# First half of the MLP in token-major form, with the hidden values turned by transposes

**Profiler page.** One profiled execution on the slowest core, in us unless ns is written; L12 is line 12 of the kernel. 1 busy time (PEld: TensorE's weight loads), 2 busy tenths in 40 slices (PEclk: granted clock), 3 DMA queues, 4 the chain that ended last, 5 costly groups with the idle time before them and its releaser, 6 DMA issues.

```text
span 1917.7 us, 27093 instructions
## 1 busy us (share of the span) xinstructions
PE 1893.5 (99%) x9554; PEld 1601.4 (84%) x9554; DVE 1174.1 (61%) x1351; ACT 924.2 (48%) x1074; POOL 66.8 (3%) x105
## 2 busy tenths in 40 slices
PE   8999999999999999999999999999999999999997
PEld 7888888888888888888888888888888888888885
DVE  6645555565656888875555676556545655565674
ACT  5544444545445555564444564344434443444563
POOL 1010000000000100000000000100000000000010
PEclk9999999999999999999999999999999999999999
DMA  6665555665555555555565566555555565556553
GB/s 227 206 229 180 175 175 173 209 211 196 195 190 185 202 172 186 181 175 193 186 208 196 176 200 220 196 186 189 190 193 188 183 197 190 182 180 202 177 182 125
DMA packets 99949, 364.62 MB, mean 190 GB/s; under 512 B 11544, under 2 KB 11688, under 8 KB 99464
## 3 DMA queue, kind: packets, MB, share of 16 engines
q1 hardware_dynamic: 96624, 351.32, 55.1%
q0 software_dynamic: 2960, 12.36, 2.0%
q10 hardware_dynamic: 304, 0.12, 0.0%
HBM read 361.60 MB, written 3.70 MB: 190 GB/s over the span
## 4 chain that ended last, share of the span: by engine, by line
PE 90%; DVE 5%; ACT 2%; issue 2%; DMA 1%; DVEq 0%; SPq 0%; ACTq 0%
PE ps L1402 25%; PE ps L1422 17%; PE ps L1423 17%; PE ps L1424 17%; PE ps L1404 13%; DVE w_lo L678 1%; ACT w_hi L317 1%; DVE xs L875 1%; DMA w_raw<-w_stream 1%; PE ps L1578 0%; DVE rg L986 0%; DVE x_sq L725 0%; DVE x_tok L1276 0%; DVE z L989 0%; DVE act L995 0%
## 5 line engine op out<-in xcount | busy, mean ns | idle before, releaser
L678 DVE TENSOR_TENSOR w_lo<-w_raw,w_hi 128x1024 fp32r<-128x1024 f32 x662 | 820.1, 1245 | 596.1 <-ACT w_hi L317 593.1
L317 ACT ACTIVATE w_hi<-w_raw 128x1024 fp32r<-128x1024 f32 x662 | 693.5, 1057 | 701.7 <-PE ps L1424 483.0
L1402 PE MATMUL ps<-act,w_hi 128*128 128x512 f32 x2320 | 822.3, 399 | 0.9 <-DVE act L1121 0.9
L1404 PE MATMUL ps<-act,w_lo 128*128 128x256 f32 x2320 | 649.1, 280 | 0.0
L1422 PE MATMUL ps<-w_hi,act 128*128 128x512 f32 x1344 | 525.9, 391 | 1.9 <-DVE act L1121 1.5
L1402 PEld LDWEIGHTS ps<-act,w_hi 128*128 128x128 f32 x2320 | 435.7, 188 | 107.4 <-issue 2.3
L1423 PE MATMUL ps<-w_lo,act 128*128 128x512 f32 x1344 | 524.0, 390 | 0.0
L1424 PE MATMUL ps<-w_hi,act 128*128 128x512 f32 x1344 | 523.9, 390 | 0.0
L1404 PEld LDWEIGHTS ps<-act,w_lo 128*128 128x128 f32 x2320 | 437.6, 189 | 0.5
L1422 PEld LDWEIGHTS ps<-w_hi,act 128*128 128x128 f32 x1344 | 252.9, 188 | 56.3 <-DVE w_lo L678 2.0
L1424 PEld LDWEIGHTS ps<-w_hi,act 128*128 128x128 f32 x1344 | 252.8, 188 | 52.9
(11 more groups left out here) (217 smaller groups left out, 841.5 us busy)
## 6 DMA issues: line engine op xcount, KB each, us to landing
w_raw<-w_stream SPq DMA_DIRECT2D x662, 512.0 KB, 3.3
a_rows<-decay_rows POOLq DMA_DIRECT2D x8, 512.0 KB, 5.9
x_T<-x_in SPq DMA_DIRECT2D x4, 512.0 KB, 8.2
x_tok<-x_tok_in POOLq DMA_DIRECT2D x4, 512.0 KB, 5.7
out<-x_tok SPq DMA_DIRECT2D x3, 512.0 KB, 2.8
bias<-bias_rows POOLq DMA_DIRECT2D x8, 128.0 KB, 3.9
gain_mix<-gains_in POOLq DMA_DIRECT2D x1, 1024.0 KB, 7.4
gain_mlp<-gains_in POOLq DMA_DIRECT2D x1, 1024.0 KB, 6.8
```

The source lines that it names most:

```text
L317: act.activation(whi[:, s, :], raw[:, s, :], ACT.Copy).then_inc(hi_ready, 1)
L678: dve.tensor_tensor(wlo[:, s, :], raw[:, s, :], whi[:, s, :], ALU.subtract)\
L1402: pe.matmul(out_, whi[:, s, at_:at_ + P], a.rearrange("p a t -> p (a t)"), start=first and i == 0, stop=False)
L1404: mm = pe.matmul(out_[:, T:2 * T], wlo[:, s, at_:at_ + P], a[:, 0, :], start=False, stop=last and i == len(kts) - 1)
```

**Timings so far.**

- median of 3 runs: 1919.25 us (1919.09 to 1919.42)
- the profiled execution's own time: 1919.52 us
- its span, first to last instruction: 1917.7 us
- PE busy: 1893.5 us, 99%
- DVE busy: 1174.1 us, 61%
- ACT busy: 924.2 us, 48%
- DMA: 364.62 MB, mean 190 GB/s

**Computes.**

```
h = rms_norm(x, g_mix_pre)            # then attention, SSD, short conv, gates, w_out
x = x + rms_norm(merged @ w_out, g_mix_post)
hm = rms_norm(x, g_mlp_pre)
u = square(relu(hm @ w_mlp_up))       # 2048 -> 8192
x = x + rms_norm(u @ w_mlp_down, g_mlp_post)   # 8192 -> 2048
gate = sigmoid(rms_norm(x, g_ple_pre) @ w_ple_gate)
x = x + rms_norm(gate * (p @ w_ple_proj), g_ple_post)
```

**Modification.** The ups of the four quarters become token-major, in 4 blocks of 8 units and 512 hidden values. Per block ACT rectifies the 256x512 result from PSUM into a tile in SBUF (`relu`, `rowbuf` and `ev` in turns), DVE squares it in place, PE transposes it with 8 transposes of 128x128 in the middle of the next block (`turn_hidden`), ACT takes the high part straight from PSUM (`split_hidden`) and DVE the rest (`hidden_rest`). The turn of a quarter's last block is placed behind the third down unit. The order of the up weights in the stream changes with it; their number does not.

```
-    ("mlp", 256, 48),
+    ("mlp", 256, 32),
...
 ACT
-            def hidden(be, b):
-                act.wait_ge(block_done, be + (BLOCK0["mlp"] + b + 1))
-                act.activation(act2[:, 2 * b:2 * b + 2, 0, :], ev[:, b % 2], ACT.Copy).then_inc(hidden_hi, 1)
+            def split_hidden(qe, b):
+                for odd in range(2):
+                    act.wait_ge(u_turned, qe + (2 * b + odd + 1))
+                    act.activation(act2[:, 4 * b + odd:4 * b + odd + 3:2, 0, :], m_bank(b, odd), ACT.Copy)\
+                       .then_inc(u_hi, 1)
+            def relu(e, be, b, first):
+                act.wait_ge(unit_done, e + (UNIT0["mlp"] + 8 * b + 8))
+                if b >= 2 or not first:
+                    act.wait_ge(u_turned, be + (2 * b - 2))
+                act.activation(hidden_tok[b % 2], pair[(BLOCK0["mlp"] + b) % 2], ACT.Relu).then_inc(u_relu, 1)
...
+                for b in range(4):
+                    for c in range(8):
+                        step(e, U + 8 * b + c)
+                        if first and b == 0 and c in (0, 2, 4):
+                            turned_split(0, c // 2 + 1, G_MLP_PRE)
+                        if first and b == 1 and c < 4:
+                            pre_squares(0, c)
+                        if b and c == 4:
+                            split_hidden(be, b - 1)
+                    relu(e, be, b, first)
                 for b in range(4):
                     for c in range(8):
                         step(e, U + 32 + 8 * b + c)
+                        if b == 0 and c == 3:
+                            split_hidden(be, 3)
...
 DVE
-                dve.wait_ge(right_copied, qe + (UP_COPIES + b + 1))
-                dve.tensor_tensor(ev[:, b % 2], pair[g][:, :, 0:T], right[:, g], ALU.add).then_inc(up_summed, 1)
-                dve.wait_ge(up_summed, qe + (b + 1))
-                dve.scalar_tensor_tensor(ev[:, b % 2], ev[:, b % 2], 0.0, ev[:, b % 2], ALU.max, ALU.mult)\
-                   .then_inc(block_done, 1)
-                dve.wait_ge(hidden_hi, qe + (b + 1))
-                dve.tensor_tensor(act2[:, 2 * b:2 * b + 2, 1, :], ev[:, b % 2],
-                                  act2[:, 2 * b:2 * b + 2, 0, :], ALU.subtract)
+            def hidden(re, b):
+                u = hidden_tok[b % 2]
+                dve.wait_ge(u_relu, re + (b + 1))
+                dve.tensor_tensor(u, u, u, ALU.mult).then_inc(block_done, 1)
+            def hidden_rest(qe, b):
+                for odd in range(2):
+                    dve.wait_ge(u_hi, qe + (2 * b + odd + 1))
+                    dst = act2[:, 4 * b + odd:4 * b + odd + 3:2]
+                    dve.tensor_tensor(dst[:, :, 1, :], m_bank(b, odd), dst[:, :, 0, :], ALU.subtract)\
+                       .then_inc(u_lo, 1)
...
 PE
-            for c in range(8):
-                unit(0, U + c, of(act1), c // 2, 0, B + c % 2, split=0)
-                turn_on(0, c)
-            with pe.Fori(0, 3) as it:
-                ups(it * 8, U + 8, it * 2, B + 2, 2)
-            downs(0, 0)
+            def turn_hidden(be, b):
+                pe.wait_ge(block_done, be + (B + b + 1))
+                if b >= 2:
+                    pe.wait_ge(u_lo, be + (2 * b - 2))
+                for odd in range(2):
+                    for a in range(2):
+                        for t in range(2):
+                            n = (2 * a + odd) * P
+                            mm = pe.transpose(m_bank(b, odd)[:, a, t * P:t * P + P],
+                                              hidden_tok[b % 2][:, t, n:n + P], ident[:, :])
+                    mm.then_inc(u_turned, 1)
+            def quarter(e, be, first=False):
+                for b in range(4):
+                    pe.wait_ge(block_done, be + (B + b - 1))
+                    for j in range(8):
+                        rows_unit(e, U + 8 * b + j, act1, 2 * j, pair[(B + b) % 2], j == 0, j == 7,
+                                  split=0 if first and b == 0 else None)
+                        if first and b == 0:
+                            turn_on(0, j)
+                        if b and j == 3:
+                            turn_hidden(be, b - 1)
+                for b in range(4):
+                    pe.wait_ge(block_done, be + (B + 4 + b - 1))
+                    for j in range(8):
+                        if b == 0 and j % 2 == 0:
+                            pe.wait_ge(u_lo, be + (j + 2))
+                        rows_unit(e, U + 32 + 8 * b + j, act2, 2 * j, pair[(B + b) % 2], j == 0, j == 7)
+                        if b == 0 and j == 2:
+                            turn_hidden(be, 3)
+            quarter(0, 0, first=True)
             with pe.Fori(1, 4) as q:
-                with pe.Fori(0, 4) as it:
-                    ups(q * 64 + it * 8, U, q * 12 + it * 2, B, 2)
-                downs(q * 64, q * 12)
+                quarter(q * 64, q * 8)
```

More of the change, by code:

```diff
@@ L260, in build @@
         p_hi, p_split = sem("p_hi"), sem("p_split")
[L261 removed]
+        u_relu, u_turned, u_hi, u_lo = sem("u_relu"), sem("u_turned"), sem("u_hi"), sem("u_lo")
         ple_gate, emb_scaled, ple_gated, ple_squared, ple_gained = (
@@ L274, in build @@
         BRANCHES = 8
-        UP_COPIES = BLOCK0["gm"] - BRANCHES
         gate = ev.rearrange("p a b t -> p (a b t)").rearrange("p (k n) -> p k n", k=2)
+        hidden_tok = (rowbuf[:, :, :], gate)
         def m_bank(j, odd):
@@ L614, in quarter @@
                         step(e, U + 32 + 8 * b + c)
+                        if b == 0 and c == 3:
+                            split_hidden(be, 3)
                     if last_:
-                        act.wait_ge(block_done, be + B + 8 + b + 1)
+                        act.wait_ge(block_done, be + B + 4 + b + 1)
                         post_squares(1, b, y[:, :, 512 * b:512 * b + 512])
@@ L620, in _ @@
             with act.Fori(1, 3) as it:
-                quarter(it * 64, it * 12)
-            quarter(192, 36, last_=True)
+                quarter(it * 64, it * 8)
+            quarter(192, 24, last_=True)
             turn(1, G_PLE_PRE)
@@ L1200, in post_gain, with quarter @@
                    .then_inc(post_gained, 1)
-            def quarter(e, be, qe, first=False, last_=False):
+            def quarter(e, qe, re, first=False, last_=False):
                 U = UNIT0["mlp"]
-                if first:
+                for b in range(4):
                     for c in range(8):
[L1206 to L1213, removed]
+                        step(e, U + 8 * b + c)
+                        if first and b == 0:
+                            turn_on(0, c, G_MLP_PRE)
+                        if first and b == 2:
                             if c == 0:
@@ L1218, in quarter @@
                                 dve.reciprocal(pre_rs[:, :], pre_rs[:, :]).then_inc(pre_inverse, 1)
-                    hidden(be, qe, b)
+                        if b and c == 4:
+                            hidden_rest(qe, b - 1)
+                    hidden(re, b)
                 if first:
@@ L1224, in quarter @@
                         step(e, U + 32 + 8 * b + c)
+                        if b == 0 and c == 3:
+                            hidden_rest(qe, 3)
                         if last_ and b and c == 3:
@@ L1234, in _ @@
             with dve.Fori(1, 3) as it:
-                quarter(it * 64, it * 12, it * 8)
+                quarter(it * 64, it * 8, it * 4)
             dve.wait_ge(gains_loaded, 32)
-            quarter(192, 36, 24, last_=True)
+            quarter(192, 24, 12, last_=True)
             turn(1, G_PLE_PRE)
@@ L1768 @@
     for q in range(4):
-        ups = _blocks(up, D * q, D * (q + 1))
-        put(ups if q else _in_turns(ups))
+        put(_rows(up[:, D * q:D * (q + 1)]))
         put(_rows(down[D * q:D * (q + 1)]))
```

15 lines of the change are left out of this document (removed).

**Effect.** Run time stayed within half a per cent, up by 0.19%.

20 runs of each: 1922.69 us (1921.15 to 1924.98) against 1919.32 us (1918.03 to 1920.78). The ratio is 1.0019, 95% interval 1.0012 to 1.0025: 3.4 us slower, just inside the 0.2% that I counted as no change, and inside the range. The forecast was 1921.4.

A forecast was written before the change was run, and what follows sets the result against it. PE was taken to bound the kernel, busy nearly throughout. Three later quarters +0.42 us and the first +1.71 gave +2.1 on 1919.52, 1921.65 profiled; the run median being 0.27 lower, forecast 1921.4 us, range 1919.0 to 1924.6.

The forecast's parts named there:

- the 0.2% that I counted as no change: Whole kernel: differences within 3.8 us, limits 1915.4 and 1923.1 us, count as no change; chance 0.76.
- What bounds the kernel: Whole MLP: only PE's own work counts; its waits there are 1.7 us, in four waits, all while x is turned.
- Step 1, form of the ups: Ups: 32 token-major units take 87.06 us against 90.44, 3.38 us less in each of the three later quarters.
- the loads fill the pair: Feature-major ups: two weight loads of 0.188 us fill a 0.353 us pair; the 256-column matmul is too short to cover its load.
- the form saves nothing: Slower rival, ups: they keep 90.44 us because of input or place, 13.5 us come back, 1934.9 us; chance 0.01.
- Step 2, turns: Transposes of hidden values in 16 blocks: each turn costs PE 0.88 us, 14.1 us in all, none hidden.
- the first rival: Slower: turns cost more than in the merge, through register instructions or PE running out of prepared work; decides from 0.99 us; chance 0.15.
- Step 3, first quarter: First quarter's ups: 93.66 us instead of 91.95 with seven turns and waits for x, 1.71 us more.
- Steps 4 to 6, what is hidden: ACT and DVE work, seam from ups to downs, rectifier's table: all covered, nothing on PE; 5 us in hand at the seam.
- their branches cost nothing that could come back: Inner loops over pairs of blocks in the old ups: dropping them priced at nothing, since 256 pairs already make up 90.44 us.
- its bounds: Around the forecast: turn at 0.79 us or 1.00, waits for x 0.36 us less or 0.7 more; 1919.3 to 1924.4 us.
- The 13.5 us of gain in form: Ups of all four quarters: hoped-for gain of token-major form, eaten by 14.1 us of turns.

The follow-up runs named there:

- run 6: Kernel before, both matmuls of a feature-major pair at 256 columns in the ups behind the first eight units, one product left out: 1819.95 us, ratio 0.9485.
- run 7: Changed kernel with two of three token-major matmuls of each piece in the ups split into two of 256 columns: 1940.4 us, ratio 1.0112.
- run 4: Changed kernel with PE's loop over the last three quarters written out: 1920.88 us, ratio 1.001.
- run 1: Changed kernel with 2 transposes in each turn of hidden values instead of 8: 1911.0 us, ratio 0.9959.
- run 2: Changed kernel with every transpose of hidden values done twice: 1936.18 us, ratio 1.0091.
- run 5: Kernel before, second matmul of a feature-major pair on 128 columns instead of 256 in the ups behind the first eight units: 1907.64 us, ratio 0.9942.
- run 3: Changed kernel with a turn's 8 transposes placed one by one between the matmuls of one unit instead of in a row: 1924.23 us, ratio 1.0025.

**Why the prediction was right, and where not.**

The sum was +2.1 us and the measurement +3.4, or 3.48 within the MLP of the profiled run. The difference of 1.35 us there is 0.76 for jumps that the sum had at nothing, 0.24 for turns in the three later quarters, and 0.35 in the first quarter. By its steps:

- *What bounds the kernel* and the method held: PE's own starts, stage by stage, give the time. Waits of PE from 1090 to 1820 us stayed at 1.8 us (before, the rows have 1.7 us in three waits, not in four).
- *Step 1, form of the ups.* The size held: eight token-major units are 21.77 us, and 3.38 us a quarter were saved. Its reason fell: "the loads fill the pair" is refuted by runs 6 and 7. The number came out all the same, because it was read from the starts of whole stages and not worked out from the loads. A feature-major unit has 16 matmuls to 12, and 4 x 0.0133 us is half of the 0.105 us by which it is dearer; the other half is the slower of the pairs' two pitches, 8 x 0.0067, for which there is no cause yet. The load of 107 ns in the Trainium skill ("TensorE: Matmul & The Clock Gate", LDWEIGHTS), which I set aside for the record's 188, is in accord with run 6, where a matmul and its load take 120 ns. Its section on the back-to-back issue gap adds 2.5 ns to a single matmul's columns, where the stages here have 13. The rival "the form saves nothing" did not come.
- *Step 2, turns.* 0.88 us was taken from a stretch of two blocks; in the MLP it is 0.90 (22.67 - 21.77, mean of the two distances), 0.4 us over 16. It was dearer as the first rival had it, by far less than the 0.99 from which that decides. Of the causes named there, register instructions are out by run 4, and a loss behind the row, whatever its length, by runs 1 and 2.
- *Step 3, first quarter.* 1.71 us expected. What is left of 3.48 once three quarters of +0.22 (177.72 without the jump, against 177.50) and the jumps are taken off is 2.06. Of the 0.35 us more, the wait for x is 0.10 (0.31 in place of 0.21 in the earlier trace rows), seven turns at 0.90 are 0.15, and the rest was not traced.
- *Steps 4 to 6, what is hidden.* All held: activation 1.03 us (1.02 expected), splits 0.586 (0.59), square 1.225 (1.22), rest 0.682 (0.68), no table load, no wait at the seam.
- *The step that was missing*: in step 1, "their branches cost nothing that could come back". True of the loops before, but the new body of PE's loop is longer, and its jump back lost 0.48 and 0.28 us in the profiled run. Written out, the median fell by 1.8 us (1922.69 to 1920.88, with runs that spread less), of which the traces account for the 0.76. The forecast of 1921.4 was 1.3 us short; the range held it, but none of its bounds stood for this term, and the median lies 0.4 us under the 1923.1 from which the prediction would have counted it as slower. That it came out on the right side is in part luck.

The 13.5 us of gain in form that the prediction set against the turns are too much by its own steps: 3.38 us in each of the three later quarters, and in the first only 91.95 - 2.64 - 0.44 - 87.06 = 1.8, together 11.9. The first quarter gains less because its pairs already ran at 0.3467 us behind the last turn of x (216 x 0.0067 = 1.4). Against these 11.9 stand 14.4 us for 128 transposes on the one engine without idle time, 0.76 at the jumps and 0.10 of longer wait: +3.4. The 26 us less on DVE don't help.

**What to carry to other kernels.**

Where one engine is busy all the time, price a change of form by the distance between starts over whole stages, and count each instruction that it adds there; work saved on engines with idle time was worth nothing here. The length of a weight load's record (0.188 us where one load went with each 0.12 us) is no bound: see what the starts do when the matmul is shortened. Try a change of layout against the cheapest disturbance of the old one first: here one idle transpose a quarter gained 2.8 us where the new layout lost 3.4. That gain hangs on a state whose cause is not known, so it can go with any other edit.

**What was not expected of the hardware.**

- Pairs of 512 and 256 columns run in one of two steady pitches, 0.3467 or 0.3533 us, set at a break and kept over hundreds of matmuls. One transpose ahead gave the fast one in two of three quarters, two transposes in none, and in run 5 one stage had the slow one where the same instructions had the fast one before. What decides was not found.
- A transpose of 128x128 costs 0.11 to 0.12 us in a row of 2, 8 or 16 and alone between long matmuls alike.
- A matmul of 128 columns beside one of 512 took 0.113 us, hardly less than one of 256 (0.12), and as much as a transpose, which has 128 columns too. Whether that is a floor of the load or of the matmul stayed open.
- The jump back of PE's long loop cost 0.5 and 0.3 us in the change (800 matmuls in the body), 1.4 and 1.5 with the same 800 where the transposes stand between long matmuls (run 3), 1.1 and 0.9 with two transposes in a turn (776), nothing with sixteen (832), and 2.1 us each time with split matmuls (1056); written out it cost nothing. So it doesn't go by length alone; where the body lies against the fetched pages would explain it, which no run separated.
